# Three edits of one kernel: modulation units cut by tiles, other PSUM banks in two attentions, and mLSTM scores of heads two to four as three rounded products

### What is the reference?

```python
# block 1, layer 0: modulation of the first norm, then projections
ada = (silu(c) @ w_ada[l] + b_ada[l])[:, None, :]        # 6 x 1024
sh1, sc1, g1, sh2, sc2, g2 = jnp.split(ada, 6, axis=-1)
u = h * (1.0 + sc1) + sh1                                # h = layer_norm(x)
z = u @ w_in[l]                                          # q, k, v and gates
...
# block 1, both layers: mLSTM, four heads of width 256
# q, k = silu(causal convolution of z); s = q @ k^T, weighted by decays, times v
...
# block 2, layer 0: stick-breaking attention, eight heads
sp = jnp.where(mask, jax.nn.softplus(z), 0.0)
rev = lax.cumsum(sp, axis=3, reverse=True)
w = jnp.exp(jnp.where(mask, z - rev, -jnp.inf))
```

### What was edited?

In the first stage unit `i` now holds the shift and the scale of tiles `2i` and `2i+1` (256 columns each). One unit is done ahead of the products; units 1 to 3 are done inside tiles 0, 2 and 4, and the transposes of x for tiles 4 to 7 follow the products of tiles 0 to 3. The projection after this stage takes bank 4. In stick-breaking, the sums of the last two key blocks share a bank. In the mLSTM, ScalarE rounds q and k of heads two to four, GpSimd makes the rest, and each score matmul becomes three.

```diff
-    FIRST = (2, 0, 3, 1)
+    FIRST = (0, 1, 2, 3)
     def first(i):
         for c in range(4):
+            for j in range(2):
+                src = A["w_ada"][0][256 * c:256 * c + 256, 1024 * j + 256 * i:1024 * j + 256 * i + 256]
...
     first(0)
-    first(1)
     for i in range(len(chunks)):
-        if i in (3, 4):
-            first(i - 1)
+        if i in (3, 4, 7):
+            first({3: 1, 4: 2, 7: 3}[i])
...
     def dve_start(v):
         for kt in range(NT + 1):
-            if kt in (0, 4):
-                for i in (0, 1) if kt == 0 else (3,):
-                    add_bias(v, FIRST[i])
+            if kt % 2 == 0 and kt < NT:
+                add_first_bias(v, kt // 2)
                 v.wait_ge(*v.prior())
-                v.ts(S1[:, kt:kt + 4], ad(0, 1, kt, 4), 1.0, None, ALU.add, None)
+                v.ts(S1[:, kt:kt + 2], ad(0, 1, kt, 2), 1.0, None, ALU.add, None)
...
                 v.ts(sq[kt % 2][:, :], H[:, kt, :], S1[:, kt:kt + 1], ad(0, 0, kt, 1), ALU.mult, ALU.add, ("s", "n0", kt))
-            if kt and kt != 4:
+            if kt:
                 dve_lo(v, "n0", kt - 1, sq)
-            if kt == 3:
-                add_bias(v, FIRST[2])
-                dve_lo(v, "n0", 3, sq)
...
     def pe_first(p, lay, nid):        # inside the loop over c and kt, k = 2 * c + kt
                 row_products(...)     # V of tile k
+                if kt == 0 and c < 3:
+                    pe_first_rows(p, 1 + c, ADA)
...                                    # q and k of tile k
-                if k in (0, 1):
-                    if k:
-                        pe_first_columns(p, 2)
-                    pe_first_rows(p, 2 + k, ADA)
-                elif k == 2:
-                    pe_first_columns(p, 3)
+                if k < 4:
+                    pe_x_turned(p, 4 + k, (4,))
+                if kt == 0 and c < 3:
+                    pe_first_columns(p, 1 + c)
...
     def qk(P, which):
-                   NT, UH, UL)
+                   NT, UH, UL, None, (4,) if lay + which == 0 and P == 1 else LIN)
...
     def scores(it, sbs):              # mLSTM, on TensorE
+        if it == 0:
             p.mm(o, T["mq"][k][:, c], T["mq"][q], kt == 0, kt == 1, ...)
+            continue
+        p.mm(o[:, :], T["mh"][k][:, c], T["mh"][q][:, :], kt == 0, False)
+        p.mm(o[:, :], T["ml"][k][:, c], T["mh"][q][:, :], False, False)
+        p.mm(o[:, :], T["mh"][k][:, c], T["ml"][q][:, :], False, kt == 1, ...)
...
     def silu(x):                      # mLSTM, on ScalarE
         a.af(t[:, :], t[:, :], ACT.Silu, key)
+        if x[1] == 0:
+            return
+        a.wait_ge(*on("act", *key))
+        a.cp(T["mh"][m_tile(x)[0]][:, :], t[:, :], ("mh",) + key[1:])
...
+    def rest(x):                      # mLSTM, on GpSimd, after the split and the masks of each step
+        g.wait_ge(*on("act", "mh", *key))
+        g.tt(T["ml"][i], T["mq"][i], T["mh"][i].bitcast(F32), ALU.subtract, ("ml",) + key)
...
     for kb in range(4):               # stick-breaking, on TensorE
-        o = bank(p, (4, 5, 6), ("su", h, kb), ("dve", ("su", h, kb)))
+        if kb == 3:
+            p.mm(o[:, 256:384], tri, sp[:, OFF[3]:OFF[4]], True, True, ("su", h, 3))
+            continue
+        o = bank(p, (4, 5, 6), ("su", h, kb), ("dve", ("su", h, (0, 1, 3)[kb])))
```

More of the change, by code:

```diff
@@ L533, in add_biases, with add_first_bias @@
              *[("ad", FILL[4 * g + j]) for j in range(4)])
[L535 to L539, removed]
+    def add_first_bias(v, i):
+        v.wait_ge(*on("pe", "adr", i))
+        o = ps(("adr", i))
+        for j in range(2):
+            v.tt(ad(0, j, 2 * i, 2), o[:, 2 * j:2 * j + 2], vec("b_ada", 0, 8 * j + 2 * i, 2), ALU.add, *([("ad", i)] if j else []))
     def wait_ada(v, blk, *js):
@@ L585, in first @@
             for c in range(4):
-                src = A["w_ada"][0][256 * c:256 * c + 256, 512 * FIRST[i]:512 * FIRST[i] + 512]
-                s.dma(W0[i][:, 2 * c:2 * c + 2, :], src.rearrange("(t p) n -> p t n", p=128), f"u{i}{c}", "all")
+                for j in range(2):
+                    src = A["w_ada"][0][256 * c:256 * c + 256, 1024 * j + 256 * i:1024 * j + 256 * i + 256]
+                    s.dma(W0[i][:, 2 * c:2 * c + 2, 256 * j:256 * j + 256], src.rearrange("(t p) n -> p t n", p=128),
+                          f"u{i}{c}", "all")
         first(0)
-        first(1)
         for i in range(len(chunks)):
-            if i in (3, 4):
-                first(i - 1)
+            if i in (3, 4, 7):
+                first({3: 1, 4: 2, 7: 3}[i])
             if i == 8:
@@ L623, in act_first_rows, with pe_x_turned @@
         a.cp(AR[i % 2][:, :], ps(("adw", i))[:, :], ("ar", i))
+    def pe_x_turned(p, kt, group):
+        o = bank(p, group, ("xt", kt), ("act", ("xh", kt)))
+        p.wait_ge(*on("dve", "xn", 3))
+        for b in range(4):
+            p.tr(o[:, b * 128:(b + 1) * 128], X0[:, b, kt * 128:(kt + 1) * 128], ident, *([("xt", kt)] if b == 3 else []))
     def pe_start(p):
@@ L629, in pe_start @@
         p.tr(o[:, 0:128], rows[:, 0, :], ident, "vt0")
[L631 to L639, removed]
-        for kt in range(3):
[L641 to L645, removed]
+        pe_first_rows(p, 0, (0, 1))
+        for kt in range(3):
+            pe_x_turned(p, kt, (4, 5, 6))
+        pe_first_columns(p, 0)
+        pe_x_turned(p, 3, (4, 5, 6))
     def dve_start(v):
@@ L700, in act_start @@
         act_first_rows(a, 0)
-        act_first_rows(a, 1)
         act_split(a, lin_end["V", 0, 0, "c", 0] + 1)
@@ L716, in act_start @@
         act_split(a, lin_end["V", 0, 0, "c", 1])
-        for kt in range(4, NT):
-            turned(kt)
         rounded(1)
+        act_first_rows(a, 1)
+        turned(4)
         act_split(a, lin_end["V", 0, 0, "c", 1] + 1)
+        rounded(2)
+        turned(5)
+        rounded(3)
+        turned(6)
         act_first_rows(a, 2)
[L722 to L725, removed]
+        turned(7)
+        act_split(a, lin_end["V", 0, 0, "c", 2] + 1)
         rounded(4)
@@ L728, in act_start @@
         rounded(5)
+        act_first_rows(a, 3)
         act_split(a, lin_end["V", 0, 0, "c", 3] + 1)
@@ L1711, in program @@
                  VS=at("VS", 94, [128, 4, 4]),
-                 mq=[at(f"mq{i}", 70 + 2 * i, [128, S]) for i in range(6)], YA=at("YA", 16, [128, NT, S]),
+                 mq=[at(f"mq{i}", 70 + 2 * i, [128, S]) for i in range(6)],
+                 ml=[at(f"mql{i}", 70 + 2 * i, [128, S], F32R) for i in range(6)],
+                 mh=[at(f"mqh{i}", (24, 26, 28, 30, 68, 82)[i], [128, S], F32R) for i in range(6)], YA=at("YA", 16, [128, NT, S]),
                  PD=[at("PF", 32, [128, 1280]), at("PB", 37, [128, 1280])],
                  xr=[at(f"xr{i}", (42, 66)[i], [128, S]) for i in range(2)],
-                 HV=at("HV", 62, [128, 4, 256]), SQ=at("SQ", 82, [128, 4, 256]), RS=ST[:, 0, 0, 0, 0:4],
+                 HV=at("HV", 62, [128, 4, 256]), SQ=at("SQ", 84, [128, 2, 256]), RS=ST[:, 0, 0, 0, 0:4],
                  NA=[at(f"NA{i}", 90 + 2 * i, [128, S]) for i in range(2)])
@@ L1778, in scores @@
             for i in range(4):
-                p.wait_ge(*on("act", "mq", lay, it, i))
+                if it:
+                    p.wait_ge(*on("act", "mh", lay, it, i))
+                    p.wait_ge(*on("pool", "ml", lay, it, i))
+                else:
+                    p.wait_ge(*on("act", "mq", lay, it, i))
             for sb in sbs:
@@ L1782, in scores @@
                 for kt in range(2):
-                    p.mm(o[:, :], T["mq"][m_tile(("mq", it, 2 + kt))[0]][:, sb * 128:(sb + 1) * 128],
-                         T["mq"][m_tile(("mq", it, kt))[0]][:, :], kt == 0, kt == 1, *([("s", lay, it, sb)] if kt else []))
+                    k, q = m_tile(("mq", it, 2 + kt))[0], m_tile(("mq", it, kt))[0]
+                    c = slice(sb * 128, sb * 128 + 128)
+                    if it == 0:
+                        p.mm(o[:, :], T["mq"][k][:, c], T["mq"][q][:, :], kt == 0, kt == 1, *([("s", lay, it, sb)] if kt else []))
+                        continue
+                    p.mm(o[:, :], T["mh"][k][:, c], T["mh"][q][:, :], kt == 0, False)
+                    p.mm(o[:, :], T["ml"][k][:, c], T["mh"][q][:, :], False, False)
+                    p.mm(o[:, :], T["mh"][k][:, c], T["ml"][q][:, :], False, kt == 1, *([("s", lay, it, sb)] if kt else []))
         def values(it, d):
@@ L1882, in spread @@
                 a.wait_ge(*on("dve", "hv", lay, h, tb))
-                a.af(T["SQ"][:, tb, :], T["HV"][:, tb, :], ACT.Square, ("hq", lay, h), accum_out=T["RS"][:, tb:tb + 1])
-            a.wait_ge(*on("act", "hq", lay, h))
+                if tb > 1:
+                    a.wait_ge(*on("act", "hq", lay, h, tb - 2))
+                a.af(T["SQ"][:, tb % 2, :], T["HV"][:, tb, :], ACT.Square, ("hq", lay, h, tb), accum_out=T["RS"][:, tb:tb + 1])
+            a.wait_ge(*on("act", "hq", lay, h, 3))
```

(22 more changed lines are left out.)

### Where does the old version spend its time?

The page is one execution under the profiler, slowest core; times in us unless marked ns, Lnnn a source line. Parts: engine busy times, 40 slices in busy tenths (PEclk is TensorE's granted clock), DMA queues, the critical chain, the costliest instruction groups (busy, mean ns, idle before and its releaser), DMA issues.

```text
span 3408.9 us, 38964 instructions
## 1 busy us (share of the span) xinstructions
PE 3351.4 (98%) x15810; PEld 2695.8 (79%) x15810; DVE 1489.3 (44%) x2376; ACT 1373.9 (40%) x2344; POOL 1360.4 (40%) x703
## 2 busy tenths in 40 slices
PE   7999999999999999999999999999999999999999
PEld 5887778878888788777887888876778887778887
DVE  3436753254332333674426333556555402543320
ACT  3545464234232444455324322254542324742221
POOL 2333434544443433343444444433344443144443
PEclk9999999999999999999999999999999999999999
DMA  6334222545554334421343655421145433123332
GB/s 228 105 112 131 69 56 82 147 142 151 166 162 121 99 105 125 123 63 54 109 141 112 180 168 154 128 77 50 50 143 165 138 97 98 38 71 103 96 93 71
DMA packets 566993, 385.31 MB, mean 113 GB/s; under 512 B 13606, under 2 KB 504310, under 8 KB 566814
## 3 DMA queue, kind: packets, MB, share of 16 engines
q1 hardware_dynamic: 564574, 379.58, 38.0%
q10 hardware_dynamic: 2240, 3.25, 0.4%
HBM read 379.27 MB, written 2.10 MB: 112 GB/s over the span
## 4 chain that ended last, share of the span: by engine, by line
PE 93%; DVE 3%; ACT 2%; POOL 1%; DMA 0%; issue 0%; SPq 0%; DVEq 0%; ACTq 0%; POOLq 0%
PE ps L179 91%; PE ps L183 2%; DVE H L154 0%; DVE NUM L146 0%; ACT UF L138 0%; DMA W<-in_w_ada 0%; ACT whi L142 0%; SPq L176 0%; DVE G L163 0%; ACT ox L138 0%; POOL wlo L146 0%; POOL UL L146 0%; ACT UH L142 0%; DVE mq L154 0%; DVE sp L154 0%
## 5 line engine op out<-in xcount | busy, mean ns | idle before, releaser
L146 POOL TENSOR_TENSOR wlo<-raw,whi 128x1024 fp32r<-128x1024 f32 (+1 forms) x540 | 1257.2, 2337 | 1849.4 <-ACT whi L142 1773.7
L179 PE MATMUL ps<-UH,whi 128*128 128x512 f32 x2656 | 1053.1, 397 | 11.6 <-ACT UH L138 5.8
L179 PE MATMUL ps<-UL,whi 128*128 128x512 f32 x2656 | 1034.9, 391 | 4.0 <-POOL UL L146 3.2
L179 PE MATMUL ps<-UH,wlo 128*128 128x512 f32 x2656 | 1035.8, 390 | 0.0
L142 ACT ACTIVATE whi<-raw 128x1024 fp32r<-128x1024 f32 (+1 forms) x540 | 548.5, 1026 | 747.4 <-PE ps L179 357.4
L179 PEld LDWEIGHTS ps<-UH,whi 128*128 128x128 f32 x2656 | 499.4, 188 | 134.3 <-ACT UH L138 11.5
L179 PEld LDWEIGHTS ps<-UL,whi 128*128 128x128 f32 x2656 | 498.6, 188 | 114.4 <-POOL UL L146 6.5
L179 PEld LDWEIGHTS ps<-UH,wlo 128*128 128x128 f32 x2656 | 499.7, 188 | 107.1 <-POOL wlo L146 2.7
L179 PE MATMUL ps<-GH,whi 128*128 128x512 f32 x704 | 275.3, 391 | 0.0
L179 PE MATMUL ps<-GL,whi 128*128 128x512 f32 x704 | 274.2, 390 | 0.0
L179 PE MATMUL ps<-GH,wlo 128*128 128x512 f32 x704 | 274.0, 389 | 0.0
(11 more groups left out here) (357 smaller groups left out, 4056.4 us busy)
## 6 DMA issues: line engine op xcount, KB each, us to landing
raw<-in_w_in SPq DMA_DIRECT2D x168, 512.0 KB, 3.9
raw<-in_w SPq DMA_DIRECT2D x120, 512.0 KB, 5.2
raw<-in_ada_w SPq DMA_DIRECT2D x96, 512.0 KB, 4.9
raw<-in_w_ada SPq DMA_DIRECT2D x80, 512.0 KB, 4.7
raw<-in_ffn_w_gate SPq DMA_DIRECT2D x44, 512.0 KB, 3.9
raw<-in_ffn_w_up SPq DMA_DIRECT2D x44, 512.0 KB, 3.9
raw<-in_ffn_w_down SPq DMA_DIRECT2D x32, 512.0 KB, 3.9
raw<-in_ev_w_in SPq DMA_DIRECT2D x20, 512.0 KB, 3.7
```

The costliest lines, as they stand in the source:

```text
L146: return self.e.tensor_tensor(o, a, b, op).then_inc(*self.done(*keys))
L179: m = self.e.matmul(o, l, r, start=start, stop=stop)
```

### How fast was the old version?

| What | Value |
|---|---|
| time, median of 3 runs | 3412.27 us (3409.8 to 3416.86) |
| profiled execution: own time, span | 3410.74 us, 3408.9 us |
| TensorE busy; granted clock, mean | 3351.4 us (98%); 0.995 |
| VectorE, ScalarE, GpSimd busy | 44%, 40%, 40% |
| first products of tiles 0, 1, 2, 3, 4 start at | 33.46, 39.63, 46.94, 51.96, 56.18 us |
| first products of tiles 5, 6, 7 start at | 61.39, 65.47, 69.55 us |
| one unit inside that stream on TensorE: sums, columns | 1.92 us, 0.95 us |
| VectorE there: bias to S1 to start of the scaled tile | 28.60, 28.79, 29.02 us |
| VectorE there: scaled tiles (two), UEL, UL | 1.00 us, 0.29 us, 0.68 us |
| ScalarE: one 128x512 copy | 0.60 us |
| TensorE, four 128x128 turns of one tile of x | 0.66 us |
| bytes moved from 10 to 40 us | 368 to 395 GB/s |

### Did it help?

The edit hardly moved the run time (+0.33%).

The changed kernel takes 3423.55 us (median of 7 runs, 3418.74 to 3425.05) beside 3411.6 us before (7 runs): a ratio of 1.0033, 95% interval 1.0023 to 1.0043. It is slower by some 12 us, where 8.7 us less had been forecast. The profiled execution has a span of 3419.0 us, 10.1 us more than before.

The account below looks back on a forecast made before the run. TensorE, busy 98% of the span, was taken to bound all three places; -8.5 (mLSTM scores) - 2.5 (stick-breaking banks) + 2.3 (first stage with the V wait spared) = -8.7 us, giving 3403.5 us, range 3394 to 3412.

Parts of the forecast that it names:

- the sum for this stage: First stage: some 12 us of losses against 7 us gained, 5 us lost, or 2.3 us with the spared V wait.
- the spared wait for V: Projection after the first stage: bank 4 spares TensorE the 2.7 us it waits for the V copies.
- The forecast's own way to a slower kernel: Late GpSimd rests: 1 us wait before each of six heads' scores; first stage loses 15 us; 3420 us; slower: chance 0.05.
- The mLSTM scores: mLSTM: twelve rounded products take 2.72 us instead of 3.43 us, 0.71 us in each of 12 groups, 8.5 us saved.
- The banks: Stick-breaking: most of a 3.3 us wait for VectorE goes, 2.5 us; projection after first stage: 2.7 us V wait spared.
- The earlier start: First stage: one unit less ahead of the products lets them start about 7 us before 33.46 us.
- the 1.4 us where ScalarE's copy of a unit's sums stands behind that of a turned tile: First stage: 1.4 us of wait where the second unit's copy stands behind a turned tile.
- The wait after each unit: First stage: VectorE puts bias, scale and next tile before the odd tile's rest; about 2 us wait after each of three units.

### Why was the prediction wrong?

The main cause of the measured outcome is the new first stage: TensorE, which takes its work in a fixed order, stood 15.4 us before tiles 1, 3, 4 and 5, and ran some 59 products at half clock behind its waits. With the old first stage and the rest of the change the kernel takes 3398.36 us; with the new one 3423.55 us. From the first product to the first attention the stage grew from 71.6 us (33.46 to 105.0) to 99.5 us (26.22 to 125.7), 27.9 us for a start that comes 7.2 us earlier: 20.7 us lost.

The step that failed is the sum for this stage. It set some 12 us of losses against a start 7 us earlier, and the spared wait for V against the rest: 2.3 us lost. In the 12 us stood 6 us for three waits behind the units, nothing for a wait before tile 4 and nothing for the clock; these measured 9.4, 6.0 and some 11 us. The forecast's own way to a slower kernel, 3420 us, had a first stage that loses 15 us, which came and was exceeded, and late rests on GpSimd in the mLSTM, which did not come.

- **The mLSTM scores, 8.5 us saved: right.** The forecast set twelve rounded products at 2.72 us against 3.43 us for four plain ones and the slow product after them: 0.71 us in each of 12 groups. The lag between the two traces fell by 4.2 us over the first mLSTM and 4.3 us over the second. In the second head the first group went from 3.53 us (421.84 us in the trace before) to 2.86 us, the second from 3.43 us (430.84) to 2.72 us (450.86). The rounding on ScalarE and the subtraction on GpSimd brought no new wait.
- **The banks, 2.5 us in stick-breaking and 2.7 us behind the first stage: right.** Stick-breaking went from 43.5 to 39.7 us, 3.8 us less, of which its waits for VectorE gave 2.1; the other 1.7 us were not traced. The wait for V is gone. Together with the mLSTM they made the kernel 0.39% faster than before when the first stage was put back.
- **The earlier start, 7 us, and the 1.4 us where ScalarE's copy of a unit's sums stands behind that of a turned tile: right** (33.46 to 26.22 us; 1.2 us).
- **The wait after each unit, about 2 us, three times: the mechanism was right, the size was not.** VectorE's bias, scale and next tile do stand ahead of the rest of the odd tile: with the rest made first, the waits before tiles 1, 3 and 5 went, and the kernel took 3408.59 us. But they were 4.05, 1.90 and 3.44 us, 9.4 us against 6. The prediction took VectorE's lengths from 28.60 to 31.35 us of the trace before, where GpSimd was almost idle. A subtraction of 128x128 that takes 0.28 us alone took 2.44 us beside one of GpSimd's; with GpSimd's moved out of its way it took 0.28 us again, and the wait before tile 1 fell to 1.91 us. The trace before showed it 4 us further on, where a scaled tile took 2.75 instead of 0.55 us. The Trainium skill, "SBUF — State Buffer", section "SBUF: two separate sides", says that VectorE, in an operation with two inputs from SBUF for one, and GpSimd need the same pair of ports, which the one that starts first holds for its whole instruction while the other blocks. This case's trace agrees: the held-up subtraction ended 0.16 us after GpSimd's (39.56 against 39.40 us).
- **The wait before tile 4, 5.97 us: not foreseen.** ScalarE's new order puts the copy of the turned (transposed) x of tile 7 ahead of the rounding of tile 4, and TensorE makes that turn only after tile 3. Then GpSimd's three subtractions in a row stretched VectorE's two (1.83 and 1.75 us instead of 0.28 and 0.68). The prediction followed VectorE's order and not ScalarE's. With tile 4 rounded ahead of that copy its wait was 0.19 us, and the kernel took 3400.19 us.
- **The clock, nothing: the largest term left out.** The sum for the stage had no term for the clock, so its products kept the full-clock pitch of 0.227 us. After each wait the granted clock was near 0.5 (0.57 from 24 to 32 us, 0.52 from 40 to 45, 0.54 from 70 to 76), the 1.2 GHz level, and about 59 products came 0.43 us apart: 59 x 0.2 = 12 us, or some 11 us when the pitch is added up product by product. With the waits left in place but filled with matmuls that nobody reads the clock stayed up except in tile 3, and the kernel took 3411.03 us, 12.5 us less by the medians; 8.9 us of it lie in this stage by the traces. The row that could have told was in the trace before: behind its wait of 2.66 us for V seven products also came some 0.43 us apart. The Trainium skill, "TensorE: Matmul & The Clock Gate", section "What's actually happening", calls the throttled clock the default, which activity releases, with 1.2 and 2.4 GHz as its two levels; the trace agrees with both levels (granted clock 0.50 from 25 to 30 us in the changed kernel, 1.00 from 33 to 73.7 us in the one before).

Put together, the stage was to lose 12.3 us after its start and lost about 32.5: 15.4 us of waits for VectorE, 1.2 us for the copy of the sums, about 11.3 us of half clock (counted in the trace by the pitch), 2.9 us for the third unit and about 1.7 us for the turned tiles. Against that stand the wait for V, its half clock and two short waits of the kernel before, 5.2 us; 32.5 - 5.2 = 27.3 of the 27.9 us measured. The 0.6 us left were not traced.

### What carries over to other kernels?

When work for a later tile moves into the stream of the engine that sets the pace, follow the order of every other engine through it: an operation that is ready but stands behind one that waits for that same stream (here the rest of tile 1 behind the bias of tile 2) holds that stream up, and making the ready one first was worth 15 us. Price each new TensorE wait with the slow products behind it too, which here cost some 11 us beside 15.4 us of waits for VectorE; where a wait cannot go, matmuls that nobody reads can hold the clock, as they did here before four tiles of five. A joined change should be read part by part: two of its parts won 13 us, and the third lost 25.

### What did the runs show that was not expected?

- TensorE's clock can fall without a long wait. With the rest made first, tile 3 started behind a wait of 1.18 us for the copied sums, with a unit's columns and turns of x before it, and eight of its products still came 0.43 us apart (49.97 to 52.95 us). At the same place in the kernel that also rounds tile 4 earlier the granted clock was 1.00.
- The same instructions can meet either level: with the old first stage put back, the first products came 0.43 us apart (33.90 to 39.61 us, granted clock 0.50), where the kernel before ran them at 1.00. One profile of each cannot tell whether this changes from one execution to the next.
- GpSimd's instruction also held up a VectorE operation of two columns: S1 (128x2) took 1.50 us and 1.39 us beside it, and 0.17 us alone. The first of these stood in the chain ahead of the first product and so put off the start. The bias addition, one of whose inputs lies in PSUM, was not held up: two took 0.23 us from 79.99 us on, while GpSimd's subtraction ran from 79.27 to 81.61 us.
